# Reordering work inside the mixer of a two-layer hybrid encoder: replication products, decay products, solver masks and head norms

**Trace summary.** The page is one execution under the profiler, slowest core; times in us unless marked ns, Lnnn a source line. Parts: engine busy times, 40 slices in busy tenths (PEclk is TensorE's granted clock), DMA queues, the critical chain, the costliest instruction groups (busy, mean ns, idle before and its releaser), DMA issues.

```text
span 2566.1 us, 37866 instructions
## 1 busy us (share of the span) xinstructions
PE 2342.3 (91%) x13936; PEld 2017.4 (79%) x13937; DVE 1558.6 (61%) x1916; ACT 1147.1 (45%) x1495; POOL 244.7 (10%) x152
## 2 busy tenths in 40 slices
PE   7988988999998988988898997999898999989894
PEld 6777744888887766844788997999798998988893
DVE  2584553444443394453687664445687767878786
ACT  3422223112223423222576554443576557767674
POOL 2533100000001443300100000000000000000001
PEclk9988988999999988989899998999899999999997
DMA  5315393222202222000797775555698887989896
GB/s 177 90 34 202 138 315 137 93 91 95 97 33 90 87 62 82 34 1 17 269 353 290 265 274 184 191 193 208 232 349 295 285 297 288 351 318 345 318 347 229
DMA packets 89740, 497.75 MB, mean 194 GB/s; under 512 B 8960, under 2 KB 9104, under 8 KB 56752
## 3 DMA queue, kind: packets, MB, share of 16 engines
q1 hardware_dynamic: 85440, 481.47, 52.3%
q0 software_dynamic: 2304, 8.39, 0.9%
q10 hardware_dynamic: 1920, 6.82, 0.8%
HBM read 480.13 MB, written 51.45 MB: 207 GB/s over the span
## 4 chain that ended last, share of the span: by engine, by line
issue 53%; PE 37%; DVE 6%; POOL 2%; ACT 1%; DMA 1%; DVEq 0%; POOLq 0%; ACTq 0%
PE ps L691 7%; PE ps L693 7%; PE ps L692 7%; PE ps L1037 5%; PE ps L904 3%; PE ps L887 2%; PE ps L995 1%; PE ps L677 1%; DVE MIX L1815 1%; POOL M L1731 0%; DVE X L2153 0%; PE ps L984 0%; DVE M L2105 0%; POOL X L1735 0%; PE ps L742 0%
## 5 line engine op out<-in xcount | busy, mean ns | idle before, releaser
L2166 DVE TENSOR_TENSOR GUR<-REG,GUR 128x2048 fp32r<-128x2048 f32 x246 | 560.4, 2290 | 157.9 <-ACT GUR L1586 146.5
L1586 ACT ACTIVATE GUR<-REG 128x2048 fp32r<-128x2048 f32 x224 | 428.2, 1915 | 111.2 <-PE ps L1169 77.9
L1155 PE MATMUL ps<-M,REG 128*128 128x144 f32 (+2 forms) x2688 | 375.9, 303 | 30.1 <-issue 30.1
L1155 PEld LDWEIGHTS ps<-M,REG 128*128 128x128 f32 x2688 | 373.2, 193 | 30.9 <-issue 30.9
L1187 PE MATMUL ps<-GUR,HTL 128*128 128x256 f32 x1680 | 216.7, 289 | 12.4 <-DVE GUR L2166 12.4
L1621 ACT ACTIVATE REG<-ps 128x208 f32<-128x208 f32 x224 | 77.2, 345 | 331.8 <-PE ps L1155 197.4
L1187 PEld LDWEIGHTS ps<-GUR,HTL 128*128 128x128 f32 x1680 | 211.5, 196 | 13.1 <-issue 13.1
L1204 PE MATMUL ps<-GUR,HTL 128*128 128x512 f32 x840 | 205.9, 399 | 0.0
L2166 DVE TENSOR_TENSOR DR<-REG,DR 128x2048 fp32r<-128x2048 f32 x67 | 153.5, 2291 | 57.6 <-ACT DR L1586 57.6
L1169 PE MATMUL ps<-M,REG 128*128 128x144 f32 (+2 forms) x1344 | 186.0, 299 | 0.0
L1169 PEld LDWEIGHTS ps<-M,REG 128*128 128x128 f32 x1344 | 183.7, 190 | 0.0
(11 more groups left out here) (322 smaller groups left out, 3580.6 us busy)
## 6 DMA issues: line engine op xcount, KB each, us to landing
REG<-in_moe_gu SPq DMA_DIRECT2D x225, 1024.0 KB, 4.8
REG<-in_moe_d SPq DMA_DIRECT2D x112, 1024.0 KB, 6.4
REG<-in_w_in SPq DMA_DIRECT2D x50, 512.0 KB, 3.9
REG<-in_ffn_gu SPq DMA_DIRECT2D x22, 1024.0 KB, 5.5
moe_in<-in_zeros SPq DMA_DIRECT2D x25, 832.0 KB, 23.8
moe_out<-in_zeros SPq DMA_DIRECT2D x16, 832.0 KB, 56.0
REG<-in_ffn_d SPq DMA_DIRECT2D x11, 1024.0 KB, 5.0
REG<-in_w_out SPq DMA_DIRECT2D x4, 2048.0 KB, 10.0
```

What stands on the lines that cost most here:

```text
L1155: ins = mm(ps[j][:, 256 * s:256 * s + width], w[:, s, k, :], xet[:, k, 0:width], start=(k == 0), stop=(k == KD - 1))
L1586: fn(dst[:, 0, :], src, ACT.Copy).then_inc(sem("w_high"), 1)
L2166: return v.tensor_tensor(dst, src, high.bitcast(F32), ALU.subtract)
```

**Old kernel.**

| What | Value |
|---|---|
| Median of three runs (lowest to highest) | 2555.95 us (2554.21 to 2556.85) |
| The profiled execution: time, span | 2567.96 us, 2566.1 us |
| TensorE busy (share of the span) | 2342.3 us (91%) |
| VectorE busy | 1558.6 us (61%) |
| ScalarE busy | 1147.1 us (45%) |
| GpSimd busy | 244.7 us (10%) |
| Mean granted TensorE clock | 0.95 |

**Reference program.**

```python
for l in range(DEPTH):
    h = rmsnorm(x, norm_mix[l])
    proj = (h @ w_in[l]).astype(f32)
    (qa, ka, va, ga, ba, aa, qb, kb, vb, xc, gc, qd, kd, vd, rd, lrd) = jnp.split(proj, SPLIT_POINTS, axis=-1)
    o_a = gated_deltanet(...)      # "a" in the kernel
    o_b = diff_attention(...)      # "b"
    o_c = rglru_block(...)         # "c"
    o_d = gla(...)                 # "d"
    mix = jnp.concatenate([o_a, o_b, o_c, o_d], axis=-1)
    x = x + mix @ w_out[l]
    h = rmsnorm(x, norm_ffn[l])
    x = x + (swiglu(...) if l % 2 == 0 else moe_swiglu(...))

# gated_deltanet, per chunk of 64 tokens
G = jnp.cumsum(to_chunks(g)[..., 0], axis=-1)          # g: one gate per head and token
kb = kc * bc
a_kk = jnp.where(strict, jnp.einsum('bhnid,bhnjd->bhnij', kb, kc) * gamma, 0.0)
rhs = jnp.concatenate([vc * bc, kb * jnp.exp(G)[..., None]], axis=-1)
sol = lax.linalg.triangular_solve(a_kk, rhs, left_side=True, lower=True, unit_diagonal=True)
a_qk = jnp.einsum('bhnid,bhnjd->bhnij', qc, kc) * gamma
# gla, per chunk
a_in = jnp.einsum('bhnid,bhnjd->bhnij', qc * jnp.exp(G - ref), kc * jnp.exp(ref - G))
qg = qc * jnp.exp(G)
kd = kc * jnp.exp(g_last[:, :, :, None, :] - G)
```

**Change tried.** Five orders are altered in both layers. Nothing is computed otherwise, and no instruction is added but the semaphore waits that go with them.

- The four groups of replication products (`gp`, `bb`) run on TensorE before the tile `kb1` and take their banks before it. VectorE forms `kbT` first, leaves `kb1`'s copy until the gate products are done, and does the head norm of group d between the multiplications of `kk` and of `qk`.
- The four decay products of the GLA group stand ahead of the three operations on four partitions that sum the DeltaNet gates.
- GpSimd writes the bias corner, with the wait for the bias DMA, ahead of the second solver level and not ahead of the first.
- ScalarE finishes logs and roots of group a before the logs of group b.
- The first four output tiles start as soon as the first of group a's two rows of heads is normed, and take the second after it.

```diff
@@ TensorE
             head_sums(l, "d")
+            gdn_rows(l)
             tiles(l, "kb1")
-        def gdn(l):
+        def gdn_rows(l):
             (gp and bb products, as before)
+        def gdn(l):
             pe.wait_ge(sem("kq_n"), of_layer(l, "kq_n", 4))
@@ TensorE, out_proj
-            pe.wait_ge(sem("mix"), of_layer(l, "mix", 6))
-            for i in range(2):
-                for n in range(2):
-                    out_part(l, "wo", i, n, range(2))
+            for k in range(2):
+                pe.wait_ge(sem("mix"), of_layer(l, "mix", 5 + k))
+                for i in range(2):
+                    for n in range(2):
+                        out_part(l, "wo", i, n, range(k, k + 1))
@@ ScalarE
             for who in "ab":
                 head_logs(l, who)
-            for who in "ab":
                 head_roots(l, who)
@@ GpSimd
-            pool.wait_ge(sem("bias_in"), 16 * H * (l + 1))
-            nc.gpsimd.memset(bias[0:CH, :, T - CH:T], NEG).then_inc(sem("bias_ready"), 1)
             for h in range(H):
                 evacuated(pool, use(("kk", l, h)))
             for n in range(LEVELS):
+                if n == 1:
+                    pool.wait_ge(sem("bias_in"), 16 * H * (l + 1))
+                    nc.gpsimd.memset(bias[0:CH, :, T - CH:T], NEG).then_inc(sem("bias_ready"), 1)
@@ VectorE, gla_decay
-            dve.wait_ge(sem("a_ln"), of_layer(l, "a_ln", 1))
-            (three operations on rows 32 to 36, the last signals a_cum)
             (four decay products, each behind its exponential)
+            dve.wait_ge(sem("a_ln"), of_layer(l, "a_ln", 1))
+            (the same three operations)
@@ VectorE, gdn
             normalise_kq(l)
-            head_norm(l, "d", 6, "d_g", srd)
-            attention_tiles(l, "kb1")
         def gdn(l):
+            dve.wait_ge(sem("kq_n"), of_layer(l, "kq_n", 4))
+            for p in range(2):
+                v.tensor_tensor(kbT[p], pad(f"k{p}"), filled(dve, use(("bb", l, p)))[:], ALU.mult).then_inc(sem("kb"), 1)
             (gp copies and differences, v times beta, gate products, without kbT)
+            attention_tiles(l, "kb1")
             for w, dst in (("kk", AT), ("qk", AQ)):
+                if w == "qk":
+                    head_norm(l, "d", 6, "d_g", srd)
                 for h in range(H):
```

More of the change, by code:

```diff
@@ L382, in build @@
         bk.take(*[("ss", l, t) for t in range(4)], ("hs", l, "d", 0), ("hs", l, "d", 1))
+        bk.take(*[("gp", l, p) for p in range(2)], *[("bb", l, p) for p in range(2)])
         pj("kb1")
-        bk.take(*[("gp", l, p) for p in range(2)], *[("bb", l, p) for p in range(2)])
         bk.take(*[("kk", l, h) for h in range(H)], *[("qk", l, h) for h in range(H)])
@@ L1919, in gla_decay @@
             v.tensor_tensor(chunks(dD2), at_token(dG, CH - 1), chunks(dG), ALU.subtract).then_inc(sem("d_dec"), 1)
-            dve.wait_ge(sem("a_ln"), of_layer(l, "a_ln", 1))
-            step(v.scalar_tensor_tensor(gt1[r, :], gt1[r, :], 0.0, gt2[r, :], ALU.max, ALU.add))
-            step(v.tensor_scalar(gt1[r, :], gt1[r, :], nA[r, l:l + 1], None, ALU.mult))
-            v.tensor_tensor_scan(BG[r, :], C("scanmask")[r, :], gt1[r, :], 0.0, ALU.mult, ALU.add).then_inc(sem("a_cum"), 1)
             dve.wait_ge(sem("d_exp"), of_layer(l, "d_exp", 1))
@@ L1932, in gla_decay @@
             v.tensor_tensor(de3, de3, kd, ALU.mult).then_inc(sem("d_prod"), 1)
+            dve.wait_ge(sem("a_ln"), of_layer(l, "a_ln", 1))
+            step(v.scalar_tensor_tensor(gt1[r, :], gt1[r, :], 0.0, gt2[r, :], ALU.max, ALU.add))
+            step(v.tensor_scalar(gt1[r, :], gt1[r, :], nA[r, l:l + 1], None, ALU.mult))
+            v.tensor_tensor_scan(BG[r, :], C("scanmask")[r, :], gt1[r, :], 0.0, ALU.mult, ALU.add).then_inc(sem("a_cum"), 1)
         def gla_scores(l):
@@ L2015, in gdn @@
                 u = use(("bb", l, p))
-                v.tensor_tensor(kbT[p], pad(f"k{p}"), filled(dve, u)[:], ALU.mult).then_inc(sem("kb"), 1)
                 dve.wait_ge(sem("silu_a"), of_layer(l, "silu_a", 5 + p))
```

**Effect.** New time over old: 0.9951, so close to no change.

The changed kernel takes 2549.05 us (median of 17 runs, 2539.86 to 2560.80) against 2561.11 us for the kernel before (17 runs, 2554.21 to 2567.16). The ratio is 0.9951, with a 95% interval of 0.9937 to 0.9965: about 12 us or 0.5% faster. That is a little under half of the 25 us forecast, and 2549.05 us lies outside the forecast's range of 2524 to 2544 us. Part of that distance is the base: the forecast set out from 2555.95 us, the median of three runs, and over 17 runs the kernel before takes 2561.11 us, 5 us more.

What follows compares the result with a forecast made beforehand. TensorE was taken to bound the mixer, with three idle places per layer to close: 5.0 + 4.4 + 3.2 = 12.6 us a layer, 25 us in two, giving 2531 us, between 2524 and 2544 us.

Steps and rivals of the forecast that it cites:

- Decay products ahead of the small rows: GLA scores in each layer: the last decay product ends near 921.1 and not 926.1, saving 5.0 us a layer.
- wanted only much later: VectorE's small rows in the GLA stage: their results are needed only much later, so the decay products can go first.
- DeltaNet part: kk scores and first masks in each layer: TensorE goes on without a break, masks start earlier; 4.4 us, between 3 and 6.
- The loss named beforehand: DeltaNet masks: head norm and qk multiplications run beside them and transposes need the qk banks, so part of the gain is lost.
- Output stage: Output projection in each layer: group a's roots and the first four matmuls come earlier, giving about 3.2 us.
- Nothing downstream has a clock of its own: Stages behind the changed places: they set no time of their own, so 12.6 us a layer gives 25 us in two.
- The path to the slower side: Between kk and solve: eight VectorE operations stretch 0.7 to 2.8 us, about 17 us a layer, ending about 2565; slower 0.03.

**Why the prediction was too high.**

The main cause of the measured 12 us is the output stage. With group a's logs and roots first and the first four output matmuls started on the first normed row, the stretch from the scan's outputs to the next norm fell from 49.6 to 44.2 us in each layer, and the dense feed-forward behind the first of them by 1.1 us. With this part alone it was the same 44.2 us, and the kernel took 2554.56 us, 0.9972 of the time before (0.9952 to 0.9991). The two parts ahead of it in the layer nearly cancel. Means of two traces each: reordering the DeltaNet part gained 2.9 and 2.4 us in the two layers, and the stretch with the decay products lost 1.8 and 1.7 us. The three parts alone, by their times, gave 7.2, 2.4 and -3.3 us, 6.3 together where the whole change gave 12; their intervals reach 5 to 6 us to either side, so the times agree with the stages but could not have told the parts apart.

- **Decay products ahead of the small rows (the three operations on four partitions that sum the gates), 5.0 us a layer: this step failed.** The last product did come early, and TensorE's wait for it fell from 6.6 to 2.2 us. What failed is the reason given for putting the small rows behind: that they are wanted only much later. Nobody waits for their results, but everything behind them in VectorE's queue waits for their end, and there stood the copies that empty four PSUM banks of the value tiles. TensorE ran eight score matmuls and then stood 3.5 us for such a bank; the scores ended at 145.3 us, where they had ended at 145.4. Later VectorE, busy without a break up to the gates, was itself the limit, with a wait of 1.9 us there, and around that wait TensorE ran at a lower clock: from 160 to 182 us of the first layer the granted clock was 0.77 in both traces, and 0.84 and 0.92 in those of the kernel before. So the gain was given back at the value tiles' banks, and the gates turned it into a loss. With the decay order alone the kernel took 1.0009 of the time before (0.9988 to 1.0031). With the small rows moved behind those copies too, the 3.5 us vanished and the scores ended 5.6 us earlier, but the wait at the gates grew to 4.2 us. Only one run of that order was made, so its gain in time stays open.
- **DeltaNet part, 4.4 us a layer: right in kind, too large.** kk did start without the gap of 4.4 us, and at full rate, which was not counted: the first 29 matmuls took 2.5 us at a granted clock of 1.00 and not 4.5 us at 0.50. So the transposes began 6.0 us earlier, counted in the first layer from the sums for the norms. The loss named beforehand, that head norm and qk multiplications would run beside the masks and the transposes need the qk banks, came true at 5.7 us a layer, more than allowed for, and the solve's first level began only about 1 us earlier. But its masks were ready sooner, so that it took 12.0 us and not 13.8. What stayed was 2.4 to 2.9 us. How much of that belongs to the bias corner, which no longer holds up the first mask, and how much to the early kk, is not shown: no run moved one without the other. With the head norm behind the qk multiplications the 5.7 us went, the solve started 5.8 us earlier and 0.7 to 1.8 us of that stayed, as its first level then waited 6.0 us for GpSimd's masks.
- **Output stage, 3.2 us a layer: right in kind, too small, as the clock was put at nothing.** With this part alone TensorE started the projection 3.2 us earlier, counted from the start of the stage. Another 2.3 us is the projection itself, 64 matmuls in 27.7 us and not 30.0. Before, the granted clock was 0.50 from 396 to 402 us, behind an idle stretch of 4.3 us; with this part the idle stretch is 1.05 us and the clock 1.00.
- **"Nothing downstream has a clock of its own": this failed too, for single executions.** The scan and attention stage, untouched, took 82.9 to 88.3 us over ten traces. Length and granted clock go together: 87.7 and 88.3 us at 0.83 to 0.84, 85.7 and 85.8 us at 0.86, 82.9 to 85.0 us at 0.88 to 0.90. What sets the clock in one execution is not shown. One and the same kernel showed 85.0 and 87.7 us. This can hide or double an effect of 3 us in a single trace. Whether the change makes the slow case more frequent is not settled: two traces of each kernel gave 86.4 us before and 87.7 us after.
- **The path to the slower side** (VectorE's eight operations each 2.8 us long beside GpSimd) was half there: each head norm operation but the first took 1.63 us and not 0.7, but the qk multiplications, with one operand in PSUM, kept their 0.6 us.

Per layer the terms were 5.0 + 4.4 + 3.2; measured they are -1.8 + 2.7 + 5.5, and 1.1 us once in the feed-forward: 13.9 us in two layers, of which the scan stage hid 2.5 us in these traces. The remaining 11.4 us agree with the timed 12. The experts are left out of this sum: their means over the two traces differ by 7.5 us, but over all ten traces kernels with and without each part of the change lie mixed.

The small rows took longer where GpSimd ran beside them: 2.72 us against 0.68 us for the same operation with and without a GpSimd operation beside it, and 2.47 to 2.49 us either way for four copies out of PSUM. The Trainium skill, page "SBUF — State Buffer", section "SBUF: two separate sides", states that VectorE and GpSimd share a port pair, and that a VectorE operation with two SBUF inputs and a GpSimd operation that reads SBUF exclude each other for a whole instruction. These numbers agree with it. In the long run beside the masks the two engines took turns, but a pair came round in about 1.66 us (VectorE operations starting at 218.81, 220.47 and 222.15 us), less than the 0.69 + 1.26 = 1.95 us of the two operations alone one after the other, so the measured durations do not exclude each other as a whole.

**What to carry to other kernels.**

When an operation is moved back because its result isn't needed yet, look at what stands behind it on its engine: each PSUM bank or buffer that those instructions free is a wait that now comes later. Follow the bank order at least one claim past the wait that closes, since here a wait of 6.6 us became 2.2 + 3.5 us and a gap of 4.4 us was followed by a wait of 5.7 us. When TensorE's idle stretch ahead of a dense run of matmuls gets shorter, count the clock too: here it was worth 2.3 us on top of 3.2. When effects are some microseconds in 2.5 ms, compare stretch by stretch between traces, and take a second trace of the same kernel to see which stretches vary by themselves.

**What the runs showed of the hardware.**

- The same code in the scan stage, with the same idle gaps, took 82.9 to 88.3 us in ten executions, with a mean granted clock from 0.83 to 0.90, the longer the lower. The output stage behind it repeats to a tenth of a microsecond: 44.2 us in all 12 layers that had the new order.
- The expert stage spans 1338.1 to 1352.0 us over the ten traces with the same code, and two traces of the kernel before gave 1351.2 and 1341.0 us. TensorE's longest wait for a split weight tile was 10.5 us in the first and 3.9 us in the second.
- Back to back, VectorE operations on two SBUF inputs and GpSimd operations on SBUF slow each other: 0.7 us became 1.63 us, and 1.26 us became 1.55 to 1.71 us. VectorE operations that read one operand from PSUM did not slow down (four multiplications 2.48 us, four copies 2.47 us).
- Behind TensorE's idle stretches of 4.3 and 4.4 us the granted clock was 0.50, for the projection until 402 us and for the kk scores until about 218 us; behind 1.05 us, and with no gap, it was 1.00.
